# The own chunks of a state space stage in a new order of steps, with the gate on VectorE

## What was changed

The list of steps is rewritten. `state` is cut into `decay` and four steps of one group each, all using the PSUM tile p_st; the cast of H to bf16 becomes two halves (`cast`) that write to one of two tiles Hb; `gate` is cut into `skip`, `gate` and `square`; `turn` and the copies of turned halves (`copy`) are apart and in halves; the weighing of x (`weigh`) leaves `open`; the first two masks of the next chunk are asked for in the last two rounds of this one. The multiply by z goes from GpSimd to VectorE; GpSimd keeps the product of x and d_skip (`times`), which waits for the gate of the chunk before, where it waited for that chunk's skip add. Lt has three tiles for two, Mt four for three. The diff, cut to its core:

```diff
-                Hb = sb(es, "Hb", [128, 2048], BF16)
+                Hb_l = sbs(es, 2, "Hb", [128, 2048], BF16)
...
-                Lt_l = sbs(es, 2, "Lt", [128, 512])
-                Mt_l = sbs(es, 3, "Mt", [128, 4, 128], BF16)
+                Lt_l = sbs(es, 3, "Lt", [128, 512])
+                Mt_l = sbs(es, 4, "Mt", [128, 4, 128], BF16)
...
                 def steps():
-
                     yield "open", 0, 0
+                    yield "weigh", 0, 0
+                    yield "mask", 0, 0
+                    yield "mask", 0, 1
                     for j in range(NOT):
-                        yield "mask", j, 0
-                        yield "mask", j, 1
+                        last = j == NOT - 1
                         for u in range(8):
                             if u + 2 < 8:
                                 yield "mask", j, u + 2
+                            elif not last:
+                                yield "mask", j + 1, u - 6
                             yield "y", j, u
-                            if u == 3 and j + 1 < NOT:
-                                yield "open", j + 1, 0
-                            if j >= 1 and u in (0, 2, 4, 6):
-                                yield ("gate", "var", "norm", "turn")[u // 2], j - 1, 0
-                        if j < NOT - 1:
-                            yield "state", j, 0
-                    for what in ("gate", "var", "norm", "turn"):
+                            if u == 0 and j >= 2:
+                                yield "copy", j - 2, 1
+                            if u == 0 and j >= 1:
+                                yield "skip", j - 1, 0
+                            if u == 1 and j >= 1:
+                                yield "gate", j - 1, 0
+                            if u == 2:
+                                if not last:
+                                    yield "decay", j, 0
+                                if j >= 1:
+                                    yield "square", j - 1, 0
+                            if 3 <= u <= 6 and not last:
+                                yield "state", j, u - 3
+                            if u == 3:
+                                if not last:
+                                    yield "open", j + 1, 0
+                                if j >= 1:
+                                    yield "var", j - 1, 0
+                            if u == 4 and j >= 1:
+                                yield "norm", j - 1, 0
+                            if u == 5:
+                                if not last:
+                                    yield "cast", j, 0
+                                if j >= 1:
+                                    yield "turn", j - 1, 0
+                            if u == 6:
+                                if j >= 1:
+                                    yield "copy", j - 1, 0
+                                if not last:
+                                    yield "weigh", j + 1, 0
+                            if u == 7:
+                                if not last:
+                                    yield "cast", j, 1
+                                if j >= 1:
+                                    yield "turn", j - 1, 1
+                                yield "times", j, 0
+                    yield "copy", NOT - 2, 1
+                    for what in ("skip", "gate", "square", "var", "norm"):
                         yield what, NOT - 1, 0
+                    for grp in range(2):
+                        yield "turn", NOT - 1, grp
+                        yield "copy", NOT - 1, grp
 
...
-                                if g == 0:
-                                    if j >= 1:
-                                        pe.wait_ge(*h_add.at(4 * j))
-                                        pe.wait_ge(*hb_done.at(j))
-                                else:
+                                if j >= 1 and g % 2 == 0:
+                                    pe.wait_ge(*hb_done.at(2 * j - 1 + g // 2))
+                                if 4 * j + g >= 1:
                                     pe.wait_ge(*tg_d.at(8 * (4 * j + g)))
-                                pe.matmul(p_yo, cfm[j % 2][:, g, :], Hb[:, g * 512:(g + 1) * 512]).then_inc(*yo_mm.up())
+                                pe.matmul(p_yo, cfm[j % 2][:, g, :], Hb_l[j % 2][:, g * 512:(g + 1) * 512]).then_inc(*yo_mm.up())
                         if what == "state":
-                            pe.wait_ge(*xw_d.at(j + 1))
-                            pst = [p_st, p_yo]
-                            pe.wait_ge(*tg_d.at(32 * j + 32))
-                            for g in range(4):
-                                if g >= 2:
-                                    pe.wait_ge(*h_add.at(4 * j + g - 1))
-                                elif j >= 1:
-                                    pe.wait_ge(*h_add.at(4 * j))
-                                pe.matmul(pst[g % 2], xsb[j % 3][:, 2048 + g * 128:2048 + (g + 1) * 128], xw_l[j % 2][:, g * 512:(g + 1) * 512]).then_inc(*st_mm.up())
+                            if u == 0:
+                                pe.wait_ge(*xw_d.at(j + 1))
+                            if 4 * j + u >= 1:
+                                pe.wait_ge(*h_add.at(4 * j + u))
+                            pe.matmul(p_st, xsb[j % 3][:, 2048 + u * 128:2048 + (u + 1) * 128], xw_l[j % 2][:, u * 512:(u + 1) * 512]).then_inc(*st_mm.up())
                         if what == "turn":
                             pe.wait_ge(*yn_d.at(j + 1))
-                            for grp in range(2):
-                                n = 2 * j + grp
-                                if n >= 1:
-                                    pe.wait_ge(*yt_d.at(n))
-                                for k in range(8):
-                                    kk = grp * 8 + k
-                                    m = pe.transpose(p_t[:, k * 128:(k + 1) * 128], ynb[:, kk * 128:(kk + 1) * 128], identb)
-                                m.then_inc(*yt_mm.up())
+                            if 2 * j + u >= 1:
+                                pe.wait_ge(*yt_d.at(2 * j + u))
+                            for k in range(8):
+                                kk = u * 8 + k
+                                m = pe.transpose(p_t[:, k * 128:(k + 1) * 128], ynb[:, kk * 128:(kk + 1) * 128], identb)
+                            m.then_inc(*yt_mm.up())
...
-                            if n >= 2:
-                                act.wait_ge(*mt_d.at(n - 1))
-                            act.activation(Lt_l[n % 2], p_seg[n % 2], AF.Exp).then_inc(*lt_d.up())
+                            if n >= 3:
...
-                        if what == "state":
-                            act.wait_ge(*h_add.at(4 * j + 4))
+                        if what == "cast":
+                            half = slice(u * 1024, (u + 1) * 1024)
+                            act.wait_ge(*h_add.at(4 * j + 2 * u + 2))
                             if j == 0:
-                                act.activation(H, H, AF.Identity, scale=flag).then_inc(*h_flag.up())
+                                act.activation(H[:, half], H[:, half], AF.Identity, scale=flag).then_inc(*h_flag.up())
                                 act.wait_ge(*h_flag.now())
-                            act.wait_ge(*yo_mm.at(4 * j + 4))
-                            act.copy(Hb, H).then_inc(*hb_done.up())
-                        if what == "gate":
+                            if j >= 1 and u == 0:
+                                act.wait_ge(*yo_mm.at(4 * j))
+                            act.copy(Hb_l[(j + 1) % 2][:, half], H[:, half]).then_inc(*hb_done.up())
+                        if what == "square":
...
-                        if what == "turn":
-                            if j >= 2:
+                        if what == "copy":
+                            if j >= 2 and u == 0:
                                 act.wait_ge(*y_st[j % 2].at(j // 2))
-                            for grp in range(2):
-                                act.wait_ge(*yt_mm.at(2 * j + grp + 1))
-                                act.copy(ynT[j % 2][:, grp * 8:(grp + 1) * 8, :], p_t.rearrange("p (k t) -> p k t", k=8)).then_inc(*yt_d.up())
+                            act.wait_ge(*yt_mm.at(2 * j + u + 1))
+                            act.copy(ynT[j % 2][:, u * 8:(u + 1) * 8, :], p_t.rearrange("p (k t) -> p k t", k=8)).then_inc(*yt_d.up())
...
-                        if what == "open":
+                        if what == "weigh":
...
-                            if n >= 3:
-                                dve.wait_ge(*yd_mm.at(n - 2))
-                            dve.tensor_tensor(Mt_l[n % 3], Lt_l[n % 2].rearrange("p (h l) -> p h l", h=4),
+                            if n >= 4:
...
+                        if what == "decay":
+                            if j >= 1:
+                                dve.wait_ge(*hb_done.at(2 * j))
```

(69 more changed lines are left out.)

## What the kernel has to compute

```python
SSM_HEADS, SSM_HEAD_DIM, SSM_GROUPS, SSM_STATE, SSM_CHUNK = 32, 64, 4, 128, 128

def ssd_chunked(x, dt, A, Bm, Cm):
    ...
    a_cs = jnp.cumsum(dt * A, axis=2)
    xdt = x * dt[..., None]
    seg = a_cs[:, :, :, None] - a_cs[:, :, None, :]
    decay = jnp.exp(jnp.where(causal, seg, -jnp.inf))
    cb = jnp.einsum('bclgn,bcsgn->bclsg', Cm, Bm)
    y_diag = jnp.einsum('bclsgr,bcsgrp->bclgrp', cb[..., None] * decay, xdt)
    decay_end = jnp.exp(a_cs[:, :, -1:] - a_cs)
    states = jnp.einsum('bcsgn,bcsgrp->bcgrpn', Bm, xdt * decay_end[..., None])
    # hs = chunk_decay * hs + states, from chunk to chunk; prev is hs ahead of the chunk
    y_off = jnp.einsum('bclgn,bcgrpn->bclgrp', Cm, prev) * jnp.exp(a_cs)[..., None]
    return y_diag + y_off

def hybrid_mixer(...):
    ...
    y = ssd_chunked(xs, dt, A, bm, cm)
    y = y + d_skip[:, None] * xs
    y = rms_norm(y.reshape(b_, s, SSM_D_INNER) * jax.nn.silu(z), ssm_norm_g)
```

## The kernel as it stood

| | |
|---|---|
| time, median of 3 runs (us) | 4123.2 |
| profiled execution, its own time (us) | 4125.8 |
| its span, slowest core (us) | 4124.3 |
| spans of the 8 cores (us) | 4079.5 to 4124.3 |
| TensorE busy, share of the span | 77% |
| VectorE busy | 43% |
| ScalarE busy | 36% |
| GpSimd busy | 19% |
| mean granted TensorE clock of this core | 0.817 |

### Its profile

One profiled execution on the slowest core, in us unless ns is written; L12 is line 12 of the kernel. 1 busy time (PEld: TensorE's weight loads), 2 busy tenths in 40 slices (PEclk: granted clock), 3 DMA queues, 4 the chain that ended last, 5 costly groups with the idle time before them and its releaser, 6 DMA issues.

```text
span 4124.3 us, 55852 instructions; the slowest of 8 cores (4079.5 to 4124.3 us)
## 1 busy us (share of the span) xinstructions
PE 3195.9 (77%) x19592; PEld 1672.4 (41%) x19592; DVE 1761.8 (43%) x1960; ACT 1484.1 (36%) x2533; POOL 790.9 (19%) x676
## 2 busy tenths in 40 slices
PE   3496999999944444442799979799999686579999
PEld 1243444444422222221466644344444354334444
DVE  3643444555565454551466642244422244312222
ACT  2522555555534444442366643211112112321111
POOL 2531000000011212211000005411035312531113
PEclk7598999999976656665555559899999898789999
DMA  8475334444252222225944334467522911256422
GB/s 200 134 239 126 93 90 111 102 98 116 90 163 74 62 73 51 71 54 131 217 149 149 126 101 158 100 125 142 108 99 92 190 58 58 97 77 76 43 77 97
DMA packets 431328, 455.20 MB, mean 110 GB/s; under 512 B 246504, under 2 KB 361200, under 8 KB 424272
## 3 DMA queue, kind: packets, MB, share of 16 engines
q1 hardware_dynamic: 280304, 351.23, 27.2%
q0 software_dynamic: 138448, 86.28, 15.3%
q10 hardware_dynamic: 12304, 14.12, 1.2%
HBM read 378.40 MB, written 142.59 MB: 126 GB/s over the span
## 4 chain that ended last, share of the span: by engine, by line
PE 62%; DVE 9%; DMA 9%; issue 7%; ACT 7%; POOL 3%; ACTq 1%; SPq 1%; POOLq 0%; DVEq 0%
PE pf2a_u L1435 8%; PE pgu_u L552 7%; PE pgu_u L706 7%; PE pgu_u L547 7%; PE pf2d_u L1453 7%; PE pf_u L2547 4%; DMA mw_u<-ada_w 3%; PE pf2d_u L1448 2%; ACT tmpg_u L1938 2%; POOL yacc_u L2021 2%; PE pcv_u L906 2%; PE pfc_u L867 2%; PE p_o_u L2320 2%; DVE n0t_u L367 1%; PE p_s_u L2283 1%
## 5 line engine op out<-in xcount | busy, mean ns | idle before, releaser
L1435 PE MATMUL pf2a_u<-hT_u,Wc_u 128*128 128x512 bf16 x1536 | 364.9, 381 | 19.6 <-DMA Wc_u<-hy_w_in 19.6
L547 PE MATMUL pgu_u<-hTn_u,Wgu_u 128*128 128x512 bf16 (+1 forms) x1584 | 345.0, 360 | 20.7 <-DMA Wgu_u<-ffn_w_up 20.7
L552 PE MATMUL pgu_u<-hTn_u,Wgu_u 128*128 128x512 bf16 (+1 forms) x1584 | 344.3, 359 | 7.6 <-DVE hid_u L601 7.6
L1562 DVE SCALAR_TENSOR_TENSOR acc_u<-raw_u,cw_u,acc_u 128x2048 f32<-128x2048 f32 x144 | 338.6, 2351 | 15.0
L706 PE MATMUL pgu_u<-Wd_u,hid_u 128*128 128x512 bf16 (+1 forms) x1452 | 319.6, 382 | 0.9 <-DVE hid_u L601 0.9
L1453 PE MATMUL pf2d_u<-hT_u,Wq_u 128*128 128x512 bf16 (+1 forms) x1472 | 305.9, 354 | 4.2 <-DMA Wq_u<-hy_w_in 4.2
L570 ACT ACTIVATE sgl_u<-pgu_u 128x512 f32<-128x512 f32 (+1 forms) x198 | 109.4, 553 | 525.5 <-PE pgu_u L547 501.9
L2416 DVE TENSOR_TENSOR Pbl_u<-Ptl_u,Eh_u 128x1024 bf16<-128x1024 f32 (+1 forms) x208 | 232.0, 1139 | 110.8 <-ACT Ptl_u L2358 108.4
L601 DVE TENSOR_TENSOR hid_u<-sgl_u,pgu_u 128x512 bf16<-128x512 f32 (+1 forms) x198 | 123.6, 629 | 333.9 <-PE pgu_u L552 315.3
L2358 ACT ACTIVATE Ptl_u<-p_s_u 128x1024 f32<-128x1024 f32 (+2 forms) x224 | 201.4, 912 | 151.3 <-PE p_s_u L2283 62.0
L1558 DVE TENSOR_SCALAR acc_u<-raw_u,cw_u,cbv_u 128x2048 f32<-128x2048 f32 x48 | 65.4, 1363 | 382.1 <-ACT xc_u L1522 240.4
(11 more groups left out here) (306 smaller groups left out, 5527.2 us busy)
## 6 DMA issues: line engine op xcount, KB each, us to landing
xt_u<-xe SPq DMA_DIRECT2D x48, 512.0 KB, 4.4
X<-xt_u SPq DMA_DIRECT2D x48, 512.0 KB, 2.7
mw_u<-ada_w SPq DMA_DIRECT2D x48, 512.0 KB, 4.9
XSB<-stg_u SPq DMA_DIRECT2D x80, 256.0 KB, 3.4
ZS<-zst_u SPq DMA_DIRECT2D x17, 1024.0 KB, 6.4
ztl_u<-ZS SPq DMA_DIRECT2D x17, 1024.0 KB, 10.1
mw_u<-ada_w POOLq DMA_DIRECT2D x32, 512.0 KB, 5.9
xt_u<-X SPq DMA_DIRECT2D x32, 512.0 KB, 4.0
```

The costliest lines, as they stand in the source:

```text
L547: m = pe.matmul(pgu[2 * (a % 3)][:, 0:n], Wgu[ft % RW][:, 0, k, :], hT[:, k, c0:c0 + n], start=(k == 0), stop=(k == 7))
L552: m = pe.matmul(pgu[2 * (a % 3) + 1][:, 0:n], Wgu[ft % RW][:, 1, k, :], hT[:, k, c0:c0 + n], start=(k == 0), stop=(k == 7))
L1435: m = pe.matmul(pf[r % 3], Wc[cbk % 2][:, k, ci * 128:(ci + 1) * 128], hT[:, k, tt * 512:(tt + 1) * 512], start=(k == 0), stop=(k == 7))
L1562: dve.scalar_tensor_tensor(acc[hv], rw[:, kk + o:kk + o + 2048], cw[:, ct * 4 + kk:ct * 4 + kk + 1], acc[hv], ALU.mult, ALU.add).then_inc( ...
```

## Measured

New time over old: 0.9543, so faster.

The kernel became faster: the ratio to the kernel before is 0.9543, with a 95% interval of 0.9513 to 0.9572. Against 4123.2 us that is 3935 us, 188 us less. The profiled execution took 3933.2 us, its slowest core, core 0, 3931.0.

The account below looks back on a forecast made before the run. The prediction took a chain through engines walking one in-order list, none full, to bound the changed stage. Shorter chunks give 140 us over 16 periods, the last gate 2 to 5 more: 4123 - 145 = 3978 us, range 3940 to 4045.

Parts of the forecast that it names:

- a chain through all engines: In the changed 661 us stage, no engine is full; engines walking the same list in order set its length.
- its list of stalls: Per chunk: ScalarE waits 7.98 us for the gate, 6.5 for the state update before the cast, again for each turned half.
- The masks ahead: Two masks of the next chunk asked for ahead, as part of the change; no gain of its own stated.
- the length of a chunk in the new order: Changed stage: 29.5 us a chunk, from a 27.5 us walk plus 2 us.
- the length in the old order: Changed stage before the change: a mean of 38 us a chunk, so 8.5 to 9 us saved over 16 periods.
- the edges of the stage: Beyond the 16 periods, the last gate was to give 2 to 5 us more.
- a walk through the new list: One chunk followed by row durations, TensorE's orders and the masks' wait behind the first turned half: about 27.5 us.
- 2 us on top: Added per chunk for VectorE beside GpSimd's skip product, loads of the next chunk and handovers.
- VectorE's work: In the changed stage, 328.6 / 17 + 2.3 = 21.6 us a chunk, the new floor.
- The ways to the other side: Two rivals: a new stall in every chunk (4160 us) or a lower clock (4050); within 2% 0.10, slower 0.02.
- A new stall as large as the old ones: Strongest rival: the in-order list couples norm, turn and next masks; nothing gained, 37 us more at worst, 4160; no own chance.
- The lower granted clock: Weaker but likelier rival: denser work lowers the clock in stage and attention; half the gain goes, 4050 us; no own chance.

## Afterwards

### Why the prediction was right in its direction and short in its size

**The mechanism.** The forecast said that no engine was full and that a chain through all engines, each walking one list in order, set the length of a chunk; spreading the steps would shorten it. That is what happened. The main cause of the 188 us is the new order of steps: with the gate left on GpSimd and all the order new, the kernel took a ratio of 0.960 to the kernel before (interval 0.947 to 0.972), 166 of the 188 us. Two parts of the order carry it. Putting only the state update (decay, four adds, casts) back to the end of the chunk cost about 80 us (ratio 0.974, interval 0.960 to 0.988). Putting only skip, gate, square, turn and copies back where they stood cost 80 us as well (ratio 0.974, interval 0.971 to 0.976). Together they make about the 166 us, though they were never put back both at once. What the added tiles for Hb, Lt and Mt give was not measured by itself: every kernel with the new order has them, and the two with a block put back lost their 80 us in spite of them, but whether the spread order would gain as much without them stays open.

**The gate.** The forecast put the gate first in its list of stalls, 4.49 us on GpSimd and 7.98 us of ScalarE's wait. Moved alone, in the old order, it gave 43 us (ratio 0.990, interval 0.983 to 0.996): 2.0 us a chunk, close to the difference of 4.49 and 2.28. The rest of the wait stayed (up to 6.1 us), with the square still right behind skip add and gate in the list. In the new order the gate's move is worth about 22 us: with the gate on GpSimd it took 3952 to 3962 us, with it on VectorE 3926 to 3939.

**The masks ahead.** The forecast named the first two masks of the next chunk, asked for in this one, as a part of the change, without a price. Taken back alone they cost nothing that can be seen: 3932 to 3936 us against 3926 to 3939. VectorE did not stand longer for the exps of the masks without them, 46.6 us in the stage against 58.7. That the other work at the edge of a chunk (the weighing of x, the skip add) fills the time is likely, but was not shown.

**The size.** Forecast were 145 us and 3978; measured were 188 and 3935, 5 us under the low end of the range, 3940 (the interval of the ratio reaches up to 3947). Two terms of the sum were mis-sized. The first is the length of a chunk in the new order, put at 29.5 us: from skip add to skip add a full chunk takes 27.5. The second is the length in the old order, put at 38 us, a mean over the stage. Such a mean (38.4 us by the skip adds) holds the short last interval, 26.5 us; a full chunk took 39.1. So a full chunk became 11.6 us shorter, where 8.5 to 9 were forecast. Over the 15 full intervals that is 174 us, the last interval gave 6 more, and the edges of the stage the other 7, where 2 to 5 were forecast.

The 29.5 was a walk through the new list, 27.5, and 2 us on top for VectorE beside GpSimd's product, for loads and for handovers. With GpSimd's products left out (and the load of xsb no longer waiting for them) a full chunk took 25.6 us. So the products cost 1.9 us a chunk, nearly all that had been allowed, and the step that was too long is the walk, by about 1.9. That its 27.5 is also the measured length is luck: the blocking that it left out and what it had too much cancel. Which of its handovers were too long was not measured.

**The collision.** GpSimd's product blocks VectorE for 3.3 to 3.4 us where they meet, which is in 15 of the 16 chunks with a decay. In 10 of them the decay takes 5.71 us for its usual 2.28; in 5 the mask product behind it takes 3.96 for its usual 0.69:

```profile
...
1512.44 6.14 POOL L2050 TENSOR_TENSOR tmp_u<-xsb_u,dsk_b_u 128x2048 f32<-128x2048 bf16 x1 [22.47 <-DVE yacc_u L2033]
...
1512.82 2.28 DVE L2020 TENSOR_TENSOR H_u<-H_u,cdec_u 128x2048 f32<-128x2048 f32 x1
...
1515.17 3.96 DVE L2010 TENSOR_TENSOR Mt_u<-Lt_u,CB_u 128x512 bf16<-128x512 f32 x1
...
```

With the products left out the kernel took 3895 to 3899 us for 3926 to 3939, so the blocking costs 29 us by the skip adds of the traces and some 38 by the times. VectorE's work, forecast as 21.6 us a chunk, was too low by this, as 401.0 / 17 = 23.6 us were busy.

**The ways to the other side.** A new stall as large as the old ones did not come: of the three waits that the forecast named, the one before the square is the largest left, 57.1 us in the stage for 135.7, and VectorE, the busiest engine, waited longest for the exps, 58.7 us for 196.9. The lower granted clock did not come either: in the stage it rose from 0.62 to 0.68 with TensorE's busy time falling from 286.9 to 241.5 us (34 of its 1832 matmul records are missing in the second), and behind the stage it stayed at 0.83.

**How the chip page bears on it.** The Trainium skill, page "SBUF — State Buffer", section "Who interferes with whom", states that a VectorE instruction with two SBUF inputs contends with a GpSimd instruction that reads SBUF, and that what they contend for is an exclusive lock. The trace agrees: 5.71 us is the decay's 2.28 and 3.43 more, and from the decay's start at 1486.41 to the product's end at 1489.97 it is 3.56 us. The same section of the Trainium skill says that issue order decides who blocks. By the profile's starts the trace does not agree: the product began at 1512.44 and the decay at 1512.82, and yet the decay ran in 2.28 us while the product took 6.14. The measurement decides: with a two-input mask product running on VectorE when GpSimd's product begins, as in both chunks shown, either engine may come next.

### What to carry to other kernels

Where several engines walk one list of steps in order and none is full, look first at which steps stand as a block that hands work to and fro, and cut them into parts between which each engine has other work; here two such blocks were worth about 80 us each (one of them with an interval of 25 to 137), and moving one operation to a faster engine in place was worth 43. Undo each part alone before believing in it: the look-ahead of two masks looked as reasonable as the rest and was worth nothing. A product put on a side engine is not free if both engines read two operands from SBUF at the same time: 3.3 us of VectorE's time went for a product of 3.9 us, a little over half of it on the path. And take the length of a period from full periods alone: here one short interval of 16 made a mean of 38.4 us out of full chunks of 39.1.

### What the runs showed of the hardware

GpSimd's product and a VectorE operation on two SBUF operands shut each other out wholly, which the forecast had not said. The decay took 2.283 us on the mean with the products left out and 4.425 with them; the product took 3.94 us when it went first and 6.14 us, 2.2 more, when the decay went first. (In the kernel before its median is 3.62 us. In the two chunks shown a mask product was still running on VectorE when it began, which may be the other 0.32.) With the gate on GpSimd too, a mask product of 0.69 us took 4.39 us beside the gate of 4.75. Which of the two goes first changed from chunk to chunk, with starts 0.38 us apart in both chunks shown, and the length of a full chunk was nearly the same either way: 27.4 us on the mean of the 10 chunks in which the product went first, 27.7 on that of the 5 in which the decay did. The granted TensorE clock did not fall as the stage became denser: 0.62 before, 0.68 after, with more TensorE work in each us.
